# A diffusion backbone's first stage by K tiles, its values from the unnormed kv part, its norm sums in another order

**Profile.** How to read it: one execution, slowest core, us unless ns; L and a number is a source line. 1 busy time by engine, 2 the same in 40 slices (tenths; PEclk the granted TensorE clock), 3 DMA queues, 4 the chain that set the end, 5 groups by cost and what they waited for, 6 DMA issues and landing times.

```text
span 1234.4 us, 19406 instructions
## 1 busy us (share of the span) xinstructions
PE 1159.1 (94%) x6954; PEld 970.9 (79%) x6954; DVE 878.1 (71%) x1340; ACT 623.3 (50%) x1056; POOL 217.3 (18%) x162
## 2 busy tenths in 40 slices
PE   5799999888999999999999879998999899999996
PEld 3577676678988888888888868886677799999996
DVE  0896888976787777776665588885988756666654
ACT  3646888734532222232222556447677456666642
POOL 0201445422100000000111100004777200000010
PEclk9899999999999999999999989999999899999999
DMA  9534132240465655564452132321212344555572
GB/s 381 193 121 135 52 103 87 69 164 8 171 224 186 203 189 170 186 211 162 162 166 67 58 103 87 100 85 35 79 59 68 103 137 164 171 176 170 165 216 65
DMA packets 48176, 168.23 MB, mean 136 GB/s; under 512 B 5232, under 2 KB 6512, under 8 KB 47856
## 3 DMA queue, kind: packets, MB, share of 16 engines
q1 hardware_dynamic: 48112, 167.38, 41.2%
HBM read 166.31 MB, written 1.05 MB: 136 GB/s over the span
## 4 chain that ended last, share of the span: by engine, by line
PE 65%; DVE 18%; ACT 9%; issue 5%; DMA 1%; POOL 1%; DVEq 0%; ACTq 0%; SPq 0%
PE bank L1737 19%; PE bank L1739 19%; PE bank L1738 19%; DVE scratch L1479 5%; DVE w_lo L1108 3%; ACT w_hi L609 2%; PE bank L2164 2%; DMA ada_start<-in_ada_w 1%; PE bank L2197 1%; ACT scratch L914 1%; DVE softmax_max L1279 1%; PE bank L2176 1%; ACT conv_in L911 1%; PE bank L2186 1%; DVE mla_h_lo L1299 1%
## 5 line engine op out<-in xcount | busy, mean ns | idle before, releaser
L1108 DVE TENSOR_TENSOR w_lo<-raw,w_hi 128x1024 fp32r<-128x1024 f32 (+1 forms) x226 | 277.1, 1228 | 133.4 <-ACT w_hi L609 133.2
L609 ACT ACTIVATE w_hi<-raw 128x1024 fp32r<-128x1024 f32 (+1 forms) x226 | 230.3, 1021 | 240.8 <-PE bank L1739 217.7
L1737 PE MATMUL bank<-ffn_h_lo,w_hi 128*128 128x258 f32 (+2 forms) x736 | 246.0, 334 | 5.7 <-DVE ffn_h_lo L1382 2.3
L1739 PE MATMUL bank<-ffn_h_hi,w_lo 128*128 128x258 f32 (+2 forms) x736 | 244.5, 332 | 0.0
L1738 PE MATMUL bank<-ffn_h_hi,w_hi 128*128 128x258 f32 (+2 forms) x736 | 244.4, 332 | 0.0
L1737 PEld LDWEIGHTS bank<-ffn_h_lo,w_hi 128*128 128x128 f32 x736 | 139.4, 189 | 21.9 <-DVE ffn_h_lo L1382 2.7
L1738 PEld LDWEIGHTS bank<-ffn_h_hi,w_hi 128*128 128x128 f32 x736 | 139.2, 189 | 14.5
L1739 PEld LDWEIGHTS bank<-ffn_h_hi,w_lo 128*128 128x128 f32 x736 | 138.9, 189 | 14.7
L465 POOL TENSOR_TENSOR scratch<-scratch 128x512 f32<-128x512 f32 (+1 forms) x24 | 34.1, 1419 | 618.3 <-ACT scratch L618 618.3
L1737 PE MATMUL bank<-ssd_h_lo,w_hi 128*128 128x256 f32 (+2 forms) x360 | 126.0, 350 | 12.4 <-DVE w_lo L1108 10.1
L1737 PE MATMUL bank<-ffn_hidden_lo,w_hi 128*128 128x256 f32 (+1 forms) x374 | 123.6, 330 | 1.0 <-DVE ffn_hidden_lo L1691 0.9
(11 more groups left out here) (275 smaller groups left out, 2185.6 us busy)
## 6 DMA issues: line engine op xcount, KB each, us to landing
raw<-in_w SPq DMA_DIRECT2D x120, 512.0 KB, 4.3
scratch<-in_vec_w SPq DMA_DIRECT2D x56, 512.0 KB, 3.5
vec_weights<-in_vec_w SPq DMA_DIRECT2D x24, 512.0 KB, 3.6
raw<-in_w_xbc SPq DMA_DIRECT2D x24, 512.0 KB, 3.5
ada_start<-in_ada_w SPq DMA_DIRECT2D x8, 1024.0 KB, 17.2
raw<-in_w_z SPq DMA_DIRECT2D x16, 512.0 KB, 3.5
raw<-in_w_so SPq DMA_DIRECT2D x16, 512.0 KB, 3.6
raw<-in_w SPq DMA_DIRECT2D x16, 384.0 KB, 4.5
```

Source lines behind the costliest of these rows:

```text
L609: A(wh[s % RING][:, 0:c], raw[s % RING][:, 0:c], ACT.Copy).then_inc(w_hi, 1)
L1108: V.tensor_tensor(wl[s % RING][:, 0:c], raw[s % RING][:, 0:c], wh[s % RING][:, 0:c].bitcast(f32), SUB).then_inc(w_lo, 1)
L1737: mm(o, lh, rl, start=first, stop=False)
L1739: return mm(o, ll, rh, start=False, stop=final)
```

**Old kernel.**

- time, median of 3: 1235.91 us (1235.59 to 1236.2)
- profiled execution: 1236.16 us, span 1234.4 us
- granted TensorE clock, mean: 0.984
- busy share PE, PEld, DVE, ACT, POOL: 94%, 79%, 71%, 50%, 18%
- chain that ended last, by engine: PE 65%, DVE 18%, ACT 9%, issue 5%, DMA 1%

**Reference program.**

```python
mod_x = jnp.split((sc @ ada_w[i] + ada_b[i])[:, None, :], 6, axis=-1)   # mod_c alike from c_ctx
hx = rms_norm(x, norm_mix[i]) * (1.0 + mod_x[1]) + mod_x[0]             # hc alike
...
proj = h @ w_in                        # 512 tokens x 1024 @ 1024 x 800
cq, ckv, kr = jnp.split(proj, [Q_LORA, Q_LORA + KV_LORA], axis=-1)
q = (rms_norm(cq, q_norm) @ w_uq).reshape(...)
kv = (rms_norm(ckv, kv_norm) @ w_ukv).reshape(...)
k_nope, v = kv[..., :QK_NOPE], kv[..., QK_NOPE:]
...
out_x = blocked_sdpa(q[:, Lc:], k, v) @ w_o
```

**Change tried.**

- x is loaded ahead of the modulation weights, in two halves, and its norm sums are taken ahead of the first modulation group.
- The modulation columns are reordered, so that each of the four groups gives shift and scale of the same two feature tiles. Each group's two tiles are normed, shifted and split as soon as the group is through.
- `w_in` comes as eight blocks of 128 rows by 896 columns. TensorE adds one K tile to all seven output tiles, in seven banks, between the modulation groups; the last two K tiles go by output tile.
- The values are multiplied from the kv part with its gain but without its norm (`cgh`, `cgl`); the eviction multiplies by the factor per token, which comes from sums with the tokens on the partitions. The keys use the normed part as before.
- Three matrix-vector pairs stand among the projection's work, five behind it.

```diff
-VEC_IN = (0, 1, 2, 4, 5)
+VEC_IN = 3
...
 # SyncE
             sp.dma_start(par[:, :], a["par"]).then_inc(par_in, 16)
+            for i in range(2):
+                sp.dma_start(X[:, 4 * i:4 * i + 4, :], a["xT"][:, 4 * i:4 * i + 4, :]).then_inc(x_in[i], 16)
             ada_start(0)
...
             ada_start(1)
-            sp.dma_start(X[:, :, :], a["xT"]).then_inc(x_in, 16)
             ada_start(2)
             ada_start(3)
+            load(IN, IN, 896, one("w_in", 0))
+            load(IN + 1, IN + 1, 896, one("w_in", 1))
             ada_start(4)
             ada_start(5)
...
+            load(IN + 2, IN + 2, 896, one("w_in", 2))
+            load(IN + 3, IN + 3, 896, one("w_in", 3))
             ada_start(6)
             ada_start(7)
...
 # ScalarE, per output tile
                 elif t < 2:
-                    square(1, t, bank[t % 2][:, :])
-                    A(cq[:, t, :], bank[t % 2][:, :], ACT.Copy).then_inc(proj_out, 1)
+                    square(1, t, bank[t][:, :])
+                    A(cgh[:, t, :], bank[t][:, :], ACT.Copy, scale=par[:, PAR["kv_norm"] + t:PAR["kv_norm"] + t + 1]).then_inc(cg_hi, 1)
+                    A(cq[:, t, :], bank[t][:, :], ACT.Copy).then_inc(proj_out, 1)
...
-                hi(IN + t + RING, IN + t + RING)
-                if t == 3:
+                if t == 2:
+                    act.wait_ge(v_sum, 1)
+                    A(v_root[:, :], bank[7][:, 0:4], ACT.Sqrt, bias=eps[:, 0:1], scale=1.0 / (128 * KKV)).then_inc(v_rooted, 1)
+                if t == 4:
                     act.wait_ge(kr_done, 1)
                     rms(1, TOK, 128 * KKV)
                     his(1, whole, lambda k, c0, c1: cnh[:, k, c0:c1], None)
...
-                A(v[:, g // 2, 512 * (g % 2):512 * (g % 2) + 512], bank[2 + g % 4][:, :], ACT.Copy).then_inc(v_out, 1)
+                A(v[:, g // 2, 512 * (g % 2):512 * (g % 2) + 512], bank[2 + g % 4][:, :], ACT.Copy, scale=v_scale[:, g // 2:g // 2 + 1]).then_inc(v_out, 1)
...
 # VectorE
+            for q in range(4):
+                start_mods(q)
+                start_value(2 * q)
+                if q == 0:
+                    lo(IN, IN)
+                start_low(2 * q)
+                start_low(2 * q + 1)
+                if q == 0:
+                    lo(IN + 1, IN + 1)
+                elif q == 1:
+                    lo(IN + 2, IN + 2)
+                    lo(IN + 3, IN + 3)
+                elif q == 2:
+                    lo(IN + 4, IN + 4)
+                    dve.wait_ge(crow_silu, 1)
+                    matvec_mla(0)
+                    lo(IN + 5, IN + 5)
+            matvec_mla(1)
+            lo(IN + 6, IN + 6)
+            matvec_mla(2)
+            lo(IN + 7, IN + 7)
+            lo(VB, VB)
+            lo(VB + 1, VB + 1)
             for t in range(7):
...
-                if t in VEC_IN:
-                    matvec_mla(VEC_IN.index(t))
-            for v in range(len(VEC_IN), VEC_HEADS):
+            lo(VB + 2, VB + 2)
+            lo(VB + 3, VB + 3)
+            for v in range(VEC_IN, VEC_HEADS):
...
 # TensorE
+            def in_all(k):
+
+                pe.wait_ge(w_lo, IN + k + 1)
+                pe.wait_ge(nlo, k + 1)
+                for t in range(7):
+                    if k == 0 and t >= 4:
+                        pe.wait_ge(*((row_cp, t - 3) if t < 6 else (root, 1)))
+                    last = in_part(k, t)
+                last.then_inc(w_used, 1)
+
+            ada_group(0)
+            pe.wait_ge(inputs_in, 16)
+            turn_ready(0)
+            turn()
+            ada_group(1)
+            in_all(0)
+            turn_ready(1)
+            turn()
+            in_all(1)
+            ada_group(2)
+            in_all(2)
+            turn_ready(2)
+            turn()
+            in_all(3)
+            ada_group(3)
+            in_all(4)
             turn_ready(3)
             turn()
-            pair(IN, (bank[0][:, :], bank[1][:, :]), lambda k: Hmh[:, k, :], lambda k: Hml[:, k, :], KD, 1, NB[0])
...
+            in_all(5)
+            pe.wait_ge(w_lo, IN + KD)
+            for t in range(7):
+                for k in (6, 7):
+                    if t == 0:
+                        pe.wait_ge(nlo, k + 1)
+                    last = in_part(k, t)
...
+                if t == 4:
+                    pe.wait_ge(v_rooted, 1)
+                    mm(bank[7][:, :], ones[:, :], T[:, 0, :], start=True, stop=False).then_inc(sq_used, 1)
+                    mm(bank[7][:, :], ones[:, :], T[:, 1, :], start=False, stop=True).then_inc(sum_done, 1)
...
             pe.wait_ge(w_lo, VB + 2)
-            pe.wait_ge(nlo, NB[2])
+            pe.wait_ge(cg_lo, 2)
+            pe.wait_ge(kr_part, 1)
             for g in range(8):
+                if g < 4:
+                    pe.wait_ge(proj_out, g + 3)
...
-                    last = three(bank[2 + g % 4][:, :], cnh[:, k, tk], cnl[:, k, tk], wh[sl][:, c], wl[sl][:, c], k == 0, k == KKV - 1)
+                    last = three(bank[2 + g % 4][:, :], cgh[:, k, tk], cgl[:, k, tk], wh[sl][:, c], wl[sl][:, c], k == 0, k == KKV - 1)
```

More of the change, by code:

```diff
@@ L61 @@
 IN = 0
-VB = IN + 7
+VB = IN + KD
 HP = VB + 2
@@ L93, in block_cols @@
     cols = [1024] * NBLK
+    for n in range(IN, IN + KD):
+        cols[n] = 896
     for n in range(HP, HP + 16):
@@ L194, in program @@
         with ExitStack() as ph:
+            sb("before_ada_start", [128, 15580], f32, ph)
             astart = sb("ada_start", [128, ADA0, 1024], f32, ph)
+        with ExitStack() as ph:
+            sb("before_c_gained", [128, 28730], f32, ph)
+            cgh, cgl = (sb(f"c_gained_{p}", [128, KKV, TOK], f32r, ph) for p in ("hi", "lo"))
         with ExitStack() as ph:
@@ L208, in program @@
             v = sb("v", [128, 4, 64 * HEADS], f32, ph)
-            q_root, q_scale, q_neg = (sb(f"q_{p}", [128, 4], f32, ph) for p in ("root", "scale", "neg"))
+            q_root, q_scale, q_neg, v_root, v_scale = (sb(p, [128, 4], f32, ph) for p in ("q_root", "q_scale", "q_neg", "v_root", "v_scale"))
             probs = sb("probs", [128, 3, 512], f32, ph)
@@ L289, in program @@
         w_hi, w_lo, w_used = sem("w_hi"), sem("w_lo"), sem("w_used")
-        par_in, x_in, inputs_in = sem("par_in"), sem("x_in"), sem("inputs_in")
+        par_in, inputs_in = sem("par_in"), sem("inputs_in")
+        x_in = [sem(f"x_in{i}") for i in range(2)]
         ones_set, silu_c = sem("ones_set"), sem("silu_c_done")
@@ L297, in program @@
         sq_ready, sq_used, root, inv = sem("sq_ready"), sem("sq_used"), sem("rms_root"), sem("rms_inv")
-        x_sq, gate_sq, gate_acc, sum_done = (sem(x) for x in ("x_squared", "gate_squared", "gate_summed", "sum_done"))
+        cg_hi, cg_lo, v_sum, v_rooted, v_rcp, in_gain, in_mm, x_sq, gate_sq, gate_acc, sum_done = (sem(x) for x in ("c_gained_hi", "c_gained_lo", "v_summed", "v_rooted", "v_inverse", "in_gain", "in_mm", "x_squared", "gate_squared", "gate_summed", "sum_done"))
         nx, nodd = sem("over_rms"), sem("normed_odd")
@@ L355, in _ @@
             ada_start(1)
-            sp.dma_start(X[:, :, :], a["xT"]).then_inc(x_in, 16)
             ada_start(2)
             ada_start(3)
+            load(IN, IN, 896, one("w_in", 0))
+            load(IN + 1, IN + 1, 896, one("w_in", 1))
             ada_start(4)
             ada_start(5)
-            for t in range(2):
-                load(IN + t, IN + t, 1024, one("w_in", t))
+            load(IN + 2, IN + 2, 896, one("w_in", 2))
+            load(IN + 3, IN + 3, 896, one("w_in", 3))
             ada_start(6)
             ada_start(7)
-            sp.dma_start(rows[:, :], a["rows"]).then_inc(inputs_in, 16)
[L366 to L373, removed]
+            load(IN + 4, IN + 4, 896, one("w_in", 4))
+            sp.dma_start(crow[:, :, :], a["crow"]).then_inc(crow_in, 16)
+            vec(0, vec_mla[:, 0, :])
+            vec(1, vec_mla[:, 1, :])
+            for t in range(5, 8):
+                load(IN + t, IN + t, 896, one("w_in", t))
+            sp.dma_start(rows[:, :], a["rows"]).then_inc(inputs_in, 16)
             for t in range(2):
@@ L724, in _ @@
             sqrt_table(0)
-            act.wait_ge(x_in, 16)
             for k in range(KD):
+                if k % 4 == 0:
+                    act.wait_ge(x_in[k // 4], 16)
                 A(T[:, k, :], X[:, k, :], ACT.Square).then_inc(x_sq, 1)
-            hi(0, 0)
-            hi(1, 1)
-            both = [(1, 0, CTX), (0, CTX, TOK)]
             rms(0, TOK, D)
-            hi(2, 2)
-            hi(3, 3)
-            his_shared(0, both, lambda k, c0, c1: Hmh[:, k, c0:c1], lambda k, m: gain[0][:, k, m:m + 1], lambda k, m: mod[0][:, k, m:m + 1])
@@ L736, in _, with start_his @@
-            act.wait_ge(crow_in, 16)
-            A(crow[:, :, :], crow[:, :, :], ACT.Silu).then_inc(crow_silu, 1)
+            def start_his(k):
+                even = k % 2 == 0
+                act.wait_ge(nv, NB[0] + k + 2) if even else act.wait_ge(nx, ODD[0] + k // 2 + 1)
```

(144 more changed lines are left out.)

12 lines of the change are left out of this document (4 added, 8 removed).

**Estimate beforehand.** TensorE was the stage's limit before; after the change, VectorE's work behind the product was. The product's 9 us gain is handed back, scores come 0.7 us later, the clock adds up to 2 us: 1236.5 us, range 1230 to 1242.

**Outcome.** Slower: a run takes 0.55% more time than it did.

The changed kernel takes 1243.5 us (median of six, 1239.4 to 1245.5) where the kernel before takes 1236.1 us in the same runs: a ratio of 1.0055, 95% interval 1.0035 to 1.0075. It is slower, and it varies: the six executions of the kernel before lie within 1.4 us (nineteen later ones within 4.8 us), those of the changed one within 6 us. The profiled execution is the fastest of them, 1239.4 us with a span of 1237.6 us, so this trace has 3.2 us of the 7.5.

What follows compares the result with a forecast made beforehand.

Steps and rivals of the forecast that it cites:

- The projection's first product starts near 24 us: Start of the projection: by K tiles the first product can begin near 24 us instead of 43.38 us.
- The last part of the projection waits for VectorE: Last two K tiles: two matrix-vector pairs of about 2.4 us precede the last weight splits; this part starts at 66 us.
- The product ends at 79 us: End of the projection's product: forecast at 79 us, some 9 us earlier than before.
- The values no longer wait for the kv norm: Values, behind the projection: forecast to be free of the wait for the norm of kv; no separate time given.
- the evictions of the last output tiles, held by that norm, last to 91 us: End of the projection: the kv norm, with its 3.35 us reciprocal, holds the last tiles' evictions to about 91 us.
- What follows is VectorE's, and its five pairs set the scores: Ahead of the first scores: five matrix-vector pairs take 15 us, to 106 us, then splits; scores at 111.4 us, 0.7 us later.
- TensorE idles twice, and the clock may add up to 2 us: Stage up to the first scores: two idle spells of TensorE; a clock like 0.58 may add up to 2 us.
- Nothing behind the scores changes: Heads, behind the first scores: forecast to stay as before, with no time gained or lost.

**Why the prediction was wrong.**

The main cause of the outcome: the change puts two waits of TensorE into a stage where it had been working almost without pause, 6.4 us for weight splits that stand behind two matrix-vector pairs on VectorE (work of 2.4 us each for a later stage) and 3.5 us for an eviction that stands behind the kv norm, and TensorE runs at half clock for 5.5 and 9.1 us behind them. The projection began 17.9 us earlier, but from there to the first scores of the attention TensorE took 21.2 us longer: 9.9 us in the two waits, 4.9 us at half clock, 6.5 us in work moved or added. With the two pairs put behind the splits, and nothing else, the kernel took 1237.4 us, level with the 1236.6 us of before and 7.3 us below the changed kernel's 1244.7 us beside it. With the kv norm moved behind the evictions and two pairs taken out of VectorE's tail instead, which removes the second wait, it took 1236.7 us, and with all of these edits 1231.9 us, where the kernel before took 1237.1 us. That the half clock follows from the waits is read from the traces; no run changed the clock and left the waits.

The prediction said 1236.5 us, 1230 to 1242, likeliest the same within 0.2%. Step by step:

- The projection's first product starts near 24 us, where it started at 43.4 before. It started at 25.4 us. Right.
- The last part of the projection waits for VectorE, which has two pairs of matrix-vector products ahead of the last splits, and starts at 66 us. It started at 66.4 us behind a wait of 6.4 us. Right, and this wait was the larger cause of the loss; the prediction had it, but as a limit to the gain.
- The product ends at 79 us. It ended at 82.3 us. Most of this is the clock: 5.5 us of half clock behind the wait take 2.8 us.
- The values no longer wait for the kv norm, and the evictions of the last output tiles, held by that norm, last to 91 us. The evictions lasted to 93.0 us. The first part was wrong: the values' fourth block waits for a bank that such an eviction frees, and so for the norm, 3.5 us of idle TensorE that again cost half clock.
- What follows is VectorE's, and its five pairs set the scores: splits of the query weights at 106 us, scores at 111.4 us. Only half right. The pairs took 14.3 us where 15 were forecast, but began later, and the splits came at 108.5 us. With two of the five pairs taken out of that tail the splits came 3.0 us earlier, and the kernel took 1243.7 us, as much as the changed kernel, with scores at 114.3 us. VectorE's tail, at 108.5 us, and TensorE, at 109.1 us, reached the query tile together, so the tail alone didn't set the scores.
- TensorE idles twice, and the clock may add up to 2 us. This is the step that failed, the term of the sum that was mis-sized, and it decided the outcome. The prediction took it as a margin on top of VectorE's tail. Half clock cost 2.8 and 4.5 us in the first trace, 7.3 us in all and 4.9 us more than the one spell of before (43.4 to 48.2 us, which cost 2.4 us, so two like it would already have been 4.8). In a second trace of the same kernel the second spell lasted 12.4 us, half clock also stood behind the first product for 3.1 us, and the scores came at 117.5 us.
- Nothing behind the scores changes. In the first trace this holds: scores 3.3 us later, span 3.2 us longer. In the second trace 1.4 us more were lost among the heads, at clocks of 0.88 and 0.95 where the first had 1.00.

So the scores were 2.6 us later than forecast in the fastest execution and 6.1 us later in the slower one that was traced. The median of 1243.5 us lies above the range, which ended at 1242. The fastest execution, 1239.4 us, lies inside it; that the changed kernel's executions would spread over 6 us, three of six above 1244 us, was in no term of the sum.

The Trainium skill, "TensorE: Matmul & The Clock Gate", section "HAM oscillation — how this bites in real kernels", describes matmul phases that wait for the next operand tile and each time start at half clock. The traces agree for the two waits of the changed kernel: both are followed by 0.63 us matmuls. With the first wait cut to 1.86 us by moving the two pairs they stayed near 0.40. With it at 1.84 us, in the kernel with all the edits, they took 0.63 us again, for 3.4 us.

**What to carry to other kernels.**

Work that is drawn forward only pays if the engine that is the limit doesn't get new waits between its start and its old place: count the waits that the new order makes, and for each add what the half clock behind it costs, which is half its length, with the length taken from rows that show one and not as a margin. Side work on the helper engine (here the matrix-vector pairs of 2.4 us for a later stage) belongs behind the splits that TensorE waits for next, in the helper's own idle time. And when two engines reach a meeting point within a microsecond of each other, shortening one of them gains nothing: move both.

**What the runs showed of the hardware that was not expected.**

- The same program can spread by what the clock does. Two traces of the changed kernel have the same waits (6.43 and 6.44, 3.51 and 3.51 us) and differ by 3.5 us at the first scores. Behind the second wait half clock lasts 9.1 us in one and 12.4 us in the other; behind the first product it lasts 3.1 us in the other and is absent in the one.
- In both spells behind the second wait, thin matmuls (one column wide, 93.12 to 96.56 us in the first trace) stand between the dense ones, and half clock lasts longer than the 5.5 us behind the first wait, where only dense ones follow. That the thin ones prolong it was not tried by itself.
- In these runs, waits of TensorE of 1.8 to 3 us fell to either side. Ahead of the query tile, 2.92 us were followed by a 0.47 us matmul and full clock up to the scores in the kernel with the norm and the tail moved, and 2.96 us by a clock of 0.60 in the kernel with all the edits. Ahead of the last part of the projection, 1.86 us were followed by full clock and 1.84 us by 3.4 us of half clock. Among the heads, the two traces of the changed kernel have a wait of 1.89 us with a clock of 1.00 behind it (213.40 us) and one of 1.88 us with a clock of 0.88 (216.90 us).
